# The last chunk of a down projection done by halves of the tokens, with the norms behind it

**Trace summary.** How to read it: one execution, slowest core, us unless ns; L and a number is a source line. 1 busy time by engine, 2 the same in 40 slices (tenths; PEclk the granted TensorE clock), 3 DMA queues, 4 the chain that set the end, 5 groups by cost and what they waited for, 6 DMA issues and landing times. The chain is left out here.

```text
span 2295.0 us, 29243 instructions
## 1 busy us (share of the span) xinstructions
PE 2152.8 (94%) x11196; PEld 1739.2 (76%) x11196; DVE 1565.8 (68%) x2275; ACT 814.1 (35%) x1117; POOL 923.3 (40%) x696
## 2 busy tenths in 40 slices
PE   5999998799899999999899998999997999999998
PEld 3887786588777888888777776688876777777876
DVE  5675506798768888888677777777995645774343
ACT  4104422577324444434322222305214423432331
POOL 0221341531243888888544543112000011788720
PEclk8999999899999999999999998999999999999999
DMA  6595722332423333332666663395356433111132
GB/s 268 196 316 172 203 85 112 111 120 84 148 72 121 118 128 123 115 120 99 215 234 199 227 239 112 141 327 157 129 176 205 165 129 116 46 47 55 56 120 83
DMA packets 148486, 337.74 MB, mean 147 GB/s; under 512 B 14006, under 2 KB 84566, under 8 KB 144216
## 3 DMA queue, kind: packets, MB, share of 16 engines
q1 hardware_dynamic: 145348, 330.75, 42.7%
q10 hardware_dynamic: 3000, 5.15, 0.6%
HBM read 259.52 MB, written 93.09 MB: 154 GB/s over the span
## 5 line engine op out<-in xcount | busy, mean ns | idle before, releaser
L282 POOL TENSOR_TENSOR w_lo<-w_staged,w_hi 128x1024 fp32r<-128x1024 f32 x26 | 65.2, 2507 | 385.6 <-ACT w_hi L232 385.5
L2181 POOL TENSOR_TENSOR w_lo<-w_staged,w_hi 128x1024 fp32r<-128x1024 f32 x31 | 79.2, 2555 | 259.1 <-ACT w_hi L2165 259.1
L232 ACT CAST w_hi<-w_staged 128x1024 fp32r<-128x1024 f32 (+1 forms) x33 | 33.8, 1023 | 212.5 <-DMA w_staged<-in_w_u 37.9
L3520 POOL TENSOR_TENSOR w_lo<-w_staged,w_hi 128x512 fp32r<-128x512 f32 x61 | 84.2, 1381 | 60.4 <-ACT w_hi L3516 60.4
L2189 PE MATMUL ps_in<-h_hi,w_hi 128*128 128x512 f32 x272 | 87.8, 404 | 7.3 <-DVE h_lo L1454 5.3
L3224 POOL TENSOR_TENSOR ff_room<-s_par 128x480 f32<-128x480 f32 x32 | 41.1, 1286 | 124.1 <-DMA scratch_cp<-ff_room 117.0
L2165 ACT CAST w_hi<-w_staged 128x1024 fp32r<-128x1024 f32 x31 | 32.5, 1049 | 163.9 <-PE ps_in L2189 115.2
L2189 PE MATMUL ps_in<-h_lo,w_hi 128*128 128x512 f32 x272 | 86.0, 397 | 0.0
L2189 PE MATMUL ps_in<-h_hi,w_lo 128*128 128x512 f32 x272 | 85.6, 396 | 0.0
L3001 DVE CUSTOM_DVE_ANT_0 att_s<-ps_s,att_bias 128x1024 f32<-128x1024 f32 x64 | 75.8, 1222 | 14.0 <-DMA att_bias<-scratch_bias 6.7
L3516 ACT CAST w_hi<-ff_room 128x512 fp32r<-128x512 f32 x60 | 36.7, 612 | 133.6 <-POOL ff_room L3537 129.1
(11 more groups left out here) (776 smaller groups left out, 6981.8 us busy)
## 6 DMA issues: line engine op xcount, KB each, us to landing
w_staged<-in_w_ff SPq DMA_DIRECT2D x46, 512.0 KB, 3.6
x_in<-in_w_ada SPq DMA_DIRECT2D x16, 1024.0 KB, 8.1
scratch_bias<-scratch_line SPq DMA_DIRECT2D x32, 512.0 KB, 8.0
att_bias<-scratch_bias SPq DMA_DIRECT2D x32, 512.0 KB, 3.3
ada_w<-in_w_ada SPq DMA_DIRECT2D x8, 2048.0 KB, 12.4
scratch_x<-x SPq DMA_DIRECT2D x3, 4096.0 KB, 13.2
scratch_ff_a<-mixed SPq DMA_DIRECT2D x22, 512.0 KB, 2.9
ff_raw<-scratch_ff_a SPq DMA_DIRECT2D x20, 512.0 KB, 5.1
```

The lines of the kernel that those rows point to most:

```text
L232: nc.scalar.copy(st.hi[i % 2][:, 0:widths[i]], st.staged[i % 2][:, 0:widths[i]]).then_inc(st.hi_ready, 1)
L282: nc.gpsimd.tensor_tensor(st.lo[i % 2][:, 0:widths[i]], st.staged[i % 2][:, 0:widths[i]], st.hi[i % 2][:, 0:widths[i]].bitcast(F32), ALU.s ...
L2181: nc.gpsimd.tensor_tensor(st.lo[i % 2][:, :], st.staged[i % 2][:, :], st.hi[i % 2][:, :].bitcast(F32), ALU.subtract).then_inc(st.split, 1)
L3520: self.nc.gpsimd.tensor_tensor(self.slot(self.st.lo, q, m), self.weights[m], self.slot(self.st.hi, q, m).bitcast(F32), ALU.subtract).then_ ...
```

**Starting point.**

| | before |
|---|---|
| median of 3 runs | 2296.79 us |
| lowest and highest | 2291.91 to 2298.29 us |
| the profiled execution | 2296.81 us, its span 2295.0 us |
| busy share of the span: PE, DVE, ACT, POOL | 94%, 68%, 35%, 40% |
| granted TensorE clock, mean over the span | 0.975 of full |

**Reference program.**

```python
u = depthwise_conv3(h2 @ w_up[i], conv_w[i], conv_b[i])
gate, val = jnp.split(u, 2, axis=-1)
x = x + g_f[:, None, :] * ((jax.nn.silu(gate) * val) @ w_down[i])
return rms_norm(x, final_norm_w)      # end of the first block
...
x = x + sincos_2d(SEQ, D_MODEL)       # then the second block: rmsnorm(x, g) and its projections
```

**Change tried.** The last chunk's 8 strips become 16 units: first the 8 strips of tokens 0 to 511, then the 8 strips of tokens 512 to 1023. Each half has its own square (ScalarE), its own sum of squares (now added up on GpSimd), its own mean, root, reciprocal and placing, and its own scaling and codes. The first half's sums stand on TensorE behind unit 9 and its placing behind unit 11; four of its scalings stand on VectorE between the adds of units 12 to 15. GpSimd adds the codes of six strips of the first half and four of the second, VectorE those of the others. The second norm's sums are made as columns: for each strip and half, four matmuls with 128 tokens' squares as the weights and one column of ones as the moving operand, after the second half's placing; the row, its two copies and its turning are gone. The rest of the diff (two semaphores merged into one, names, constructors) is cut.

```diff
+            def last_unit(u):
+                h, s = divmod(u, KD)
+                place, a = places[(WHOLE + u // 2) % 3][:, u % 2 * BANK:(u % 2 + 1) * BANK], h * BANK
+                pe.wait_ge(added, WHOLE - 2 + u // 2 if u < 6 else WHOLE + u - 5)
+                for j in (LASTJ - 1, LASTJ):
+                    (_, w_hi, w_lo), (_, a_hi, a_lo) = w_parts(j), a_parts(j)
+                    for part, (w, r) in enumerate(((w_hi, a_hi), (w_hi, a_lo), (w_lo, a_hi))):
+                        last = nc.tensor.matmul(place, w[:, s * P:(s + 1) * P], r[:, a:a + BANK],
+                                                start=(j < LASTJ and part == 0), stop=(j == LASTJ and part == 2))
+                last.then_inc(down, 1)
...
-            for n in range(2, STRIPS):
+            for n in range(2, WHOLE):
...
-            into.first.last_sums(pe)
-            into.counts(pe)
+            pe.wait_ge(low_down, 4 * (CHUNKS - 1) + 2)
+            for u in range(into.UNITS):
+                last_unit(u)
+                if u == KD + 1:
+                    pe.wait_ge(mats.taken, 2 * mats.N)
+                    into.sums(pe, 0)
+                if u == KD + 3:
+                    into.place(pe, 0)
+            into.sums(pe, 1)
+            keep_warm(nc, g, ps[2][:, 0:2 * P], 2)
+            into.place(pe, 1)
+            for h in range(2):
+                into.counts(pe, h)
...
-            for k in range(KD - 1):
-                act.wait_ge(added, KD * (CHUNKS - 1) + k + 1)
-                into.first.squares(act, [k])
-            into.first.load_root(act)
-            into.first.last_squares(act, (added, STRIPS))
-            into.first.root(act)
+            into.load_root(act)
             early.all_stored(act)
-            into.squares(act)
+            for u in range(into.UNITS):
+                into.square(act, u)
+                if u == KD + 1:
+                    into.root(act, 0)
+            into.root(act, 1)
+            act.wait_ge(down, WHOLE + into.UNITS)
+            for h in range(2):
+                into.squares_4(act, h)
+            for h in range(2):
+                into.settle_scalar(act, h)
...
+            def last_add(u):
+                h, s = divmod(u, KD)
+                at, a = places[(WHOLE + u // 2) % 3][:, u % 2 * BANK:(u % 2 + 1) * BANK], h * BANK
+                dve.wait_ge(down, WHOLE + u + 1)
+                dve.wait_ge(added, WHOLE - KD + s + 1)
+                nc.vector.scalar_tensor_tensor(x[:, s, a:a + BANK], at, gate_f[:, s:s + 1], x[:, s, a:a + BANK], ALU.mult, ALU.add).then_inc(added, 1)
...
-                if c == CHUNKS - 1:
-                    into.first.adds(dve, ([s - 1] if 0 < s < KD else []) if s < KD - 1 else [])
-                    if s == KD - 2:
-                        into.first.adds(dve, [s])
-            into.vector(dve)
+            for u in range(into.UNITS):
+                last_add(u)
+                if u == KD + 1:
+                    into.mean(dve, 0)
+                if u == KD + 2:
+                    into.inverse(dve, 0)
+                if u >= KD + 4:
+                    into.scale(dve, 0, [u - KD - 4])
+            into.scale(dve, 0, (4, 5))
+            into.mean(dve, 1)
+            into.scale(dve, 0, (6, 7))
+            into.inverse(dve, 1)
+            into.codes_by_dve(dve, 0)
+            into.scale(dve, 1, range(KD))
+            into.codes_by_dve(dve, 1)
+            for h in range(2):
+                into.settle_vector(dve, h)
...
+    BY_POOL = (6, 4)
+    ORDER = ((0, 1, 2, 3, 6, 4, 7, 5), (0, 4, 1, 5, 2, 6, 3, 7))
+    ADDS = KD - 2
+    TILES = BANK // P
...
+    def square(self, act, u):
+        h, k = divmod(u, KD)
+        act.wait_ge(self.done[0], self.done[1] + u + 1)
+        if u >= len(self.rooms):
+            before, b = divmod(u - len(self.rooms), KD)
+            if b == KD - 1:
+                act.wait_ge(self.summed, before + 1)
+            else:
+                act.wait_ge(self.gathered, self.ADDS * before + max(b, 1))
+        self.nc.scalar.activation(self.rooms[u % len(self.rooms)], self.x[:, k, self.half(h)], ACT.Square).then_inc(self.squared, 1)
+
+    def gather(self, pool, h):
+        for k in range(1, KD - 1):
+            u = h * KD + k
+            pool.wait_ge(self.squared, u + 1)
+            if k > 1:
+                pool.wait_ge(self.gathered, self.ADDS * h + k - 1)
+            here = self.rooms[(u - 1) % len(self.rooms)] if k == 1 else self.acc[h]
+            self.nc.gpsimd.tensor_tensor(self.acc[h], here, self.rooms[u % len(self.rooms)], ALU.add).then_inc(self.gathered, 1)
+
+    def sums(self, pe, h):
+        at, u = h * BANK, h * KD + KD - 1
+        pe.wait_ge(self.gathered, self.ADDS * (h + 1))
+        for j in range(self.TILES):
+            self.nc.tensor.matmul(self.ps[:, at + j:at + j + 1], self.acc[h][:, j * P:(j + 1) * P], self.g.ones[:, 0:1],
+                                  start=(j == 0), stop=False)
+        pe.wait_ge(self.squared, u + 1)
+        for j in range(self.TILES):
+            last = self.nc.tensor.matmul(self.ps[:, at + j:at + j + 1], self.rooms[u % len(self.rooms)][:, j * P:(j + 1) * P],
+                                         self.g.ones[:, 0:1], start=False, stop=(j == self.TILES - 1))
+        last.then_inc(self.summed, 1)
+
+    def mean(self, dve, h):
+        dve.wait_ge(self.summed, h + 1)
+        self.nc.vector.tensor_scalar(self.cols[:, h * self.TILES:(h + 1) * self.TILES], self.ps[:, h * BANK:h * BANK + self.TILES],
+                                     1.0 / D, EPS, ALU.mult, ALU.add).then_inc(self.inverted, 1)
+
+    def root(self, act, h):
+        here = self.cols[:, h * self.TILES:(h + 1) * self.TILES]
+        act.wait_ge(self.inverted, 2 * h + 1)
+        self.nc.scalar.activation(here, here, ACT.Sqrt).then_inc(self.rooted, 1)
+
+    def inverse(self, dve, h):
+        here = self.cols[:, h * self.TILES:(h + 1) * self.TILES]
+        dve.wait_ge(self.rooted, h + 1)
+        self.nc.vector.reciprocal(here, here).then_inc(self.inverted, 1)
+
+    def place(self, pe, h):
+        pe.wait_ge(self.inverted, 2 * h + 2)
+        for j in range(h * self.TILES, (h + 1) * self.TILES):
+            last = self.nc.tensor.matmul(self.ps[:, j * P:(j + 1) * P], self.cols[:, j:j + 1].to_broadcast([P, P]),
+                                         self.g.consts[:, CONST["ident"]:CONST["ident"] + P], start=True, stop=True)
+        last.then_inc(self.spread, 1)
+
+    def scale(self, dve, h, ks):
+        for k in ks:
+            dve.wait_ge(self.spread, h + 1)
+            here = self.x[:, k, self.half(h)]
+            self.nc.vector.scalar_tensor_tensor(here, here, self.g.vecs[:, VEC["final_norm"] + k:VEC["final_norm"] + k + 1],
+                                                self.ps[:, self.half(h)], ALU.mult, ALU.mult).then_inc(self.scaled, 1)
+
...
+    def codes_by_pool(self, pool):
+        for h in range(2):
+            for k in range(self.BY_POOL[h]):
+                self.code(self.nc.gpsimd, pool, h, k).then_inc(self.by_pool, 1)
+
+    def codes_by_dve(self, dve, h):
+        for k in range(self.BY_POOL[h], KD):
+            self.code(self.nc.vector, dve, h, k).then_inc(self.by_dve, 1)
+
...
-    def squares(self, act):
-        for k in range(KD):
-            self.coded(act, k)
-            self.nc.scalar.activation(self.sq[k], self.x[:, k, :], ACT.Square).then_inc(self.squared, 1)
-        act.wait_ge(self.in_row, 1)
-        self.nc.scalar.copy(self.row[:, 0:BANK], self.second.ps[0:1, 0:BANK]).then_inc(self.row_by_act, 1)
-        self.second.root(act)
-
-    def counts(self, pe):
-        self.first.spread(pe)
-        second = self.second
-        for k in range(KD):
-            pe.wait_ge(self.squared, k + 1)
-            for a in range(0, L, BANK):
-                last = self.nc.tensor.matmul(second.ps[0:1, a:a + BANK], self.g.ones[:, 0:1], self.sq[k][:, a:a + BANK],
-                                             start=(k == 0), stop=(k == KD - 1))
-        last.then_inc(self.in_row, 1)
-        pe.wait_ge(self.row_by_act, 1)
-        pe.wait_ge(self.row_by_dve, 1)
-        for j in range(second.tiles):
-            last = self.nc.tensor.matmul(self.first.ps[:, j:j + 1], self.row[:, j * P:(j + 1) * P], self.g.ones[0:1, 0:1], start=True, stop=True)
-        last.then_inc(second.nm.summed, 1)
+            engine.wait_ge(self.by_dve, sum(KD - m for m in self.BY_POOL[0:h]) + k - n + 1)
+
+    def squares_4(self, act, h):
+        for k in self.ORDER[h]:
+            self.coded(act, h, k)
+            self.nc.scalar.activation(self.sq[k][:, self.half(h)], self.x[:, k, self.half(h)], ACT.Square).then_inc(self.squared_4, 1)
+
+    def counts(self, pe, h):
+        for i, k in enumerate(self.ORDER[h]):
+            pe.wait_ge(self.squared_4, h * KD + i + 1)
+            for j in range(self.TILES):
+                at = h * BANK + j
```

(115 more changed lines are left out.)

**After the run.** The edit hardly moved the run time (+0.35%).

| | before | with the change |
|---|---|---|
| median of 19 runs each | 2293.05 us | 2300.3 us |
| lowest and highest | 2289.68 to 2299.08 us | 2294.88 to 2312.5 us |
| ratio | | 1.0035, 95% interval 1.0023 to 1.0046 |
| profiled execution, its span | 2296.81 us, 2295.0 us | 2304.62 us, 2302.8 us |
| granted clock over the span | 0.975 | 0.971 |

The kernel became slower by 0.35%, 7 to 8 us: the medians are 7.3 us apart (2300.3 - 2293.05), and 0.0035 x 2293 is 8.0 us. The timeline of the changed kernel, from the first half's sums to the end of the stage, answers to the earlier trace rows. Times count from the start of the span, so a row stands later also where an earlier stage took longer.

What follows compares the result with a forecast made beforehand. The chain between engines, from the last down matmul (1411.5 us) to the stage's reciprocal, was taken as the bound: placing to 1421.7, 27 us of column sums, 0.8 more, 1449.5 against 1448.7; hence 2295.5 us, range 2285 to 2301.

Steps and rivals of the forecast that it cites:

- the stage itself: Last chunk's chain to the second norm's reciprocal: placing ends about 1421.7, column sums 27 us, root and inverse 0.8, ending 1449.5.
- forecast at 2.9: TensorE's 16 + 8 extra rows before its last unit take about 2.9 us, so the products end near 1414.4.
- 32 matmuls of 512 columns: The second norm's sums in the kernel before, last in its stage: 16.8 us, then row copies and turning.
- what the overlap gains, the column form gives back: At the stage's end, the halves' gain and the column sums' cost cancel: 1449.5 us against 1448.7.
- The rival that was given the larger chance: Full clock through the column sums: 15 us, stage ends near 1438, time 2286 us; faster by over 0.3% got 0.30.

**Why the prediction was right in its mechanism and wrong in its outcome.**

**The main cause.** The kernel became slower because the second norm's sums as columns, 27 us at half clock, cost more than the halves of the tokens bring. These two things were measured apart. The halves of the tokens make the kernel faster: with them, but with the second norm's sums as rows as before, the kernel took 2286.88 us, 0.9965 of the kernel before. The sums as columns make it slower: with them alone the kernel took 2306.29 us, 1.0051 of it. The changed kernel, at 1.0035, is the two effects together, and in it the columns cost more than alone: about 16 us (0.9965 to 1.0035 of 2293 us) instead of 11 to 12. With the halves, the row form that they replace stood right behind the placing and took 14.31 us at a mean clock of 0.97; in the kernel before it began 4.5 us behind the placing and took 16.79 and 16.00 us in two traces. Of the 16 us, 11 lie in the stage and the start of the next (104.7 us on the mean of two traces against 93.6), and 5 behind (806.3 against 801.1).

**Right: the stage itself.** The prediction said that the second half's placing would end 32.2 us after the last chunk's first product (1421.7 - 1389.5), and that 27 us of column rows at half clock and 0.8 us of root and reciprocal follow, 60.0 us in all. The two traces of the changed kernel show 60.7 and 59.9 us, with 27.31 and 27.30 us of column rows. The products end 2.8 us later than before for the sums and placing put between them (24.8 us from first to last instead of 22.0), as forecast at 2.9. (What the prediction calls 32 matmuls of 512 columns in the kernel before are 16 matmuls in 32 rows; the time it gives for them is right.)

**Wrong: "what the overlap gains, the column form gives back".** The comparison had 1449.5 us against 1448.7 us for the stage's end, so a difference of 0.8 us, and a forecast of no change. The step that failed is this balance. By the prediction's own numbers the halves bring the placing's end 2.2 us forward (1423.9 to 1421.7), and from there the column form takes 3.0 us longer than the row form (27.8 against 24.8). Measured on the whole kernel, the halves alone bring 8.2 us and the columns with them cost about 16. The two sides of the comparison with the kernel before were mis-sized as follows.

- The kernel before's end was taken from its one trace as if it were fixed. Its stage was 59.2 us there and 55.3 us in a second trace (1446.77 - 1391.48), because its own short pieces of TensorE work, between waits, ran at the full clock more of the time: the first norm's sums 4.02 us instead of 5.95, the placing 2.42 instead of 3.62. The changed stage has no such better course: its long block ran at half clock in both traces. Over the longer stretch up to the next stage's steady products, the means are 100.9 us before (103.3, 98.4) and 104.7 us with the change (105.1, 104.3), 3.8 us of the loss.
- The time behind the stage was taken to be the same, as its code is. It was 802.2 and 802.8 us before, 806.3 us in both traces of the changed kernel, 3.8 us more on the mean. Together with 0.5 us ahead of the stretch (1391.0 against 1390.5 on the mean of two traces each), that makes the 8.1 us by which the spans of these traces differ (2302.0 against 2293.9); the medians differ by 7.3 us.

**The rival that was given the larger chance.** The prediction held the full clock through the column rows to be the strongest other way, with 2286 us, and gave a faster kernel 0.30 and a slower one 0.16. In all traces with single columns the clock stayed at 0.50 from the first such row of the block to the last. All of these blocks began at 0.50, and no run has one that begins at 1.00; the 32 such rows of the first norm in the kernel before did begin at 1.00, and the clock fell to 0.50 within them in both traces. The kernel with 128 columns, where the clock did rise, came to 2289.3 us, so the price of that rival was near; its chance looks too high, as the row read for the prediction had already shown 0.50 within the first norm's column sums. The Trainium skill (TensorE: Matmul & The Clock Gate, "What's actually happening") says that TensorE is throttled by default and that activity releases it, with two levels; the traces agree on the levels, 0.50 and 1.00. The same page ("Why this matters for your kernels") advises to keep TensorE continuously busy to get the full clock; here TensorE was busy for 27.29 of 27.30 us and the clock stayed at 0.50, so for this block the measurement decides, and the advice did not help.

**A small cost not seen.** GpSimd's adding of the second half's squares, 1.29 us each, ended late: TensorE waited 1.65 us for it before the second half's sums. It is not the cause of the loss: the placing ended within 0.7 us of the forecast, and the faster kernel with the sums as rows has the same wait of 1.65 us. Whether the clock would have stayed up without the wait was not run.

**What stays open.** Why the unchanged code behind takes one of two times, 801 to 803 or 806.3 to 806.5 us. It is not the length of the stretch ahead: the kernel with 128 columns had the shortest of all, 90.1 us, and took 806.3 us behind it. It does not look like chance either: the longer time stands in all four traces of kernels with the full 64 column matmuls, of one or of 128 columns, and in none of the other four. Of the 4.1 us between the first traces of the kernel before and the changed one, 1.4 us are there by 717 us behind the cut; then the weights of the last projection keep TensorE waiting 1.1 us longer (2.30 us instead of 1.23), and the clock falls behind that wait (0.89 over 15 us, where the other four traces show 1.00), which gives the rest. In the four longer traces a transfer of instructions (queue q8 of the DMA) falls at 715 us behind the cut, into the arrival of these weights; in the other four the nearest ones stand at 699 to 701 and 727 to 731 us. So more matmuls ahead may move the code's own transfers onto the weights; that is argued from these coincidences, and no run isolated it.

**What to carry to other kernels.**

Price a matmul for a sum by its rows and the clock they will get, not by the columns it moves: 128 rows with one column each took 27.3 us at half clock, 32 rows of 512 columns with the copies and the turning behind them 16.8 us to the end of the stage, and both make the same sums. When a change bundles an overlap with another form of the work behind it, price and run the two apart; here the overlap alone brought 8 us (ratio 0.9965), and the form took back about 16 (from 0.9965 to 1.0035 of 2293 us). And where short pieces of TensorE work alternate with waits, read two traces before taking a stage's length as fixed: this one differed by 3.9 us between two runs of the same kernel.

**What the runs showed of the hardware that was not expected.**

- Matmuls that load 128 columns of weights and move 128 columns of ones ran at 0.117 us a row (14.94 us for 128), while those that moved a single column took 0.213 us a row (27.31 us for 128). The wider ones were the cheaper because the clock was at 1.00 for nearly all of them, and at 0.50 for all of the others.
- Code that no kernel here changes, from the 150th matmul of the next projection on, took 801.1 to 802.8 us in four traces and 806.3 to 806.5 us in four others, with the granted clock of one 15 us window at 1.00 in all of the first and 0.89 in all of the second. The longer time stood in all four traces of kernels with 64 matmuls for the second norm's column sums, and there TensorE waited 2.17 to 2.41 us for weights at one place where the others show 1.23 to 1.28 us.
